# Turning the residual-stream tiles on VectorE instead of TensorE in a two-layer decoder trunk

## The edit

The transposes of finished chunks in the stages out, down and ple0 are taken from TensorE. VectorE makes them with the transpose of 32x32 blocks that the `up` chunks had already: 16 instructions of 32 partitions per chunk, four after each of its slots 3 to 6, from `h` into the buffer `sg`. ScalarE then rounds `sg` to the high part at slot 7, and VectorE writes the low part at the end of slot 7. The `up` chunks use the same functions, and so move from slots 4 to 7, 8 and 9 to slots 3 to 6 and 7. The chunks of the attention inputs, xb and yb are still turned by TensorE.

```diff
-    resid = Kind("resid", "v", 2, True)
+    resid = Kind("resid", "v", move=True)
...
-        ple = Kind("ple", "v", 0 if last else 2, True)
+        ple = Kind("ple", "v", move=not last)
...
 # ScalarE
+            def round_tiles(q, i, r):
+                if not q.kinds[r].move:
+                    return
+                c = column(q, i, r)
+                hi = X[q.dst][0]
+                act.wait_ge(tiles_turned, move_no(q, i, r))
+                if q.gain is None:
+                    ins = nc.scalar.activation(tiles_of(hi, c), sgT, ACT.Copy)
+                else:
+                    for k in range(4):
+                        ins = nc.scalar.activation(hi[:, 4 * c + k], sgT[:, k], ACT.Copy,
+                                                   scale=gain_ap(q.gain, 4 * c + k))
+                ins.then_inc(tiles_hi, 1)
...
                     split_slot(q, i, r, j)
-                    if (c := hid_chunk(q, i, r, j, 0)) is not None:
-                        round_hid(*c)
+                    if j == 7:
+                        round_tiles(*prev)
...
                     if j == 7 and not in_attention:
                         aftermath(*prev)
...
 # VectorE
+            def turn_tiles(q, i, r, c):
+                k = q.kinds[r]
+                if not k.move:
+                    return
+                dve.wait_ge(evac["v"], evac_no(q, i, r)[1])
+                col = column(q, i, r)
+                rows = stage[:] if k.name == "up" else h[:, :, col * CW:(col + 1) * CW]
+                src = rows.rearrange("p m (k d) -> p k m d", k=4)[:, :, :, 32 * c:32 * c + 32]
+                dst = sgT[32 * c:32 * c + 32].rearrange("p k (m t) -> p k m t", m=NT)
                 for a in range(4):
+                    ins = nc.vector.transpose(dst[:, :, :, 32 * a:32 * a + 32], src[32 * a:32 * a + 32])
                 if c == 3:
+                    ins.then_inc(tiles_turned, 1)
+
+            def split_tiles(q, i, r):
+                if not q.kinds[r].move:
+                    return
+                c = column(q, i, r)
+                hi, lo = X[q.dst]
+                dve.wait_ge(tiles_hi, move_no(q, i, r))
+                if q.gain is None:
+                    ins = nc.vector.tensor_tensor(tiles_of(lo, c), sgT, tiles_of(hi, c).bitcast(F32), ALU.subtract)
+                else:
+                    for k in range(4):
+                        ins = nc.vector.scalar_tensor_tensor(
+                            out=lo[:, 4 * c + k], in0=sgT[:, k], scalar=gain_ap(q.gain, 4 * c + k),
+                            in1=hi[:, 4 * c + k].bitcast(F32), op0=ALU.mult, op1=ALU.subtract)
+                ins.then_inc(tiles_ready, 1)
...
                     split_slot(q, i, r, j)
...
                     if j == 7 and not in_attention:
                         aftermath(*prev)
...
                     if j == 3:
                         evacuate(*prev)
-                    if prev[0].kinds[prev[2]].name == "up" and 4 <= j < 8:
-                        turn_hid(prev[0], prev[1], j - 4)
-                    if (c := hid_chunk(q, i, r, j, 1)) is not None:
-                        split_hid(*c)
+                    if 3 <= j < 7:
+                        turn_tiles(*prev, j - 3)
+                    if j == 7:
+                        split_tiles(*prev)
...
 # TensorE
-                    elif q.src == "H":
-                        pe.wait_ge(hid_ready, hid_no(q.before, (2 * j + 1) // 4))
+                    elif q.before and q.before.per_move:
+                        pe.wait_ge(tiles_ready, move_no(*maker(q.before, (2 * j + 1) // 4)))
...
-                elif k.name in ("resid", "ple"):
-                    c = 2 * i + r
-                    transpose4(lambda m, f: h[:, m, c * CW + f * P:c * CW + (f + 1) * P], t0)
```

More of the change, by code:

```diff
@@ L64, with __init__ @@
 class Kind:
-    def __init__(self, name, evac, banks=0, split=False):
+    def __init__(self, name, evac, banks=0, split=False, move=False):
         self.name, self.evac, self.banks, self.split = name, evac, banks, split
+        self.move = move
 class Phase:
@@ L111, in build_phases @@
                         gain=2 + layer, dst="A", stat=1 + 3 * layer))
-        ph.append(Phase(f"ffn{layer}", 11, (8, 8), (Kind("gate", "a"), Kind("up", "v")), "A",
+        ph.append(Phase(f"ffn{layer}", 11, (8, 8), (Kind("gate", "a"), Kind("up", "v", move=True)), "A",
                         (0, 0), (f"w_gate{layer}", f"w_up{layer}"), first_turn=True, loop=True,
@@ L123, in build_phases @@
                         stat=6 if last else 3))
-    slot, va, turn, hi = 0, {"v": 0, "a": 0}, 8, 8
+    slot, va, turn, hi, move = 0, {"v": 0, "a": 0}, 8, 8, 0
     for p in ph:
@@ L133, in build_phases @@
         p.per_hi = sum(k.banks for k in p.kinds if k.split)
+        p.move0, p.per_move = move, sum(k.move for k in p.kinds)
+        move += p.per_move * p.pairs
         p.per_v = {e: sum(k.evac == e for k in p.kinds) for e in "va"}
@@ L168, in hi_no, with move_no, maker @@
     return i * p.per_hi + (p.hi0 + sum(k.banks for k in p.kinds[:r] if k.split))
+def move_no(p, i, r):
+    return i * p.per_move + (p.move0 + sum(k.move for k in p.kinds[:r + 1]))
+def maker(p, c):
+    return (p, c, 1) if p.loop else (p, *divmod(c, 2))
 def two_before(p, i, r):
@@ L342, in trunk @@
         turned, turn_hi, turn_used = sem("turned"), sem("turn_hi"), sem("turn_used")
-        hid_turned, hid_rounded, hid_ready = sem("hid_turned"), sem("hid_rounded"), sem("hid_ready")
+        tiles_turned = sem("tiles_turned")
+        tiles_hi, tiles_ready = sem("tiles_hi"), sem("tiles_ready")
         consts, ident_ready, gmix_in = sem("consts"), sem("ident_ready"), sem("gmix_in")
@@ L420, in trunk, with tiles_of, column @@
         sgT = sg[:].rearrange("p m c -> p (m c)").rearrange("p (k t) -> p k t", k=4)
[L422 to L432, removed]
+        def tiles_of(t, c):
+            return t[:, slice(4 * c, 4 * c + 4) if isinstance(c, int) else bass.ds(4 * c, 4), :]
+        def column(q, i, r):
+            return i if q.loop else 2 * i + r
         block = ctx.enter_context(nc.Block())
@@ L567, in evacuate @@
                         if m == 0 and not (isinstance(i, int) and i == 0):
-                            act.wait_ge(hid_ready, hid_no(q, i - 1))
-                        elif m == 0 and q.name == "ffn1":
-                            act.wait_ge(hid_ready, hid_no(q, -1))
+                            act.wait_ge(tiles_ready, move_no(q, i - 1, 1))
+                        elif m == 0:
+                            act.wait_ge(tiles_ready, q.move0)
                         ins = nc.scalar.activation(sg[:, m], acc, ACT.Silu, scale=rs)
@@ L574, in evacuate @@
                             act.wait_ge(evac["v"], evac_no(q, i, r)[1] - 1)
+                        if m == 0:
+                            act.wait_ge(tiles_ready, move_no(q, i, r) - q.kinds[r].move)
                         ins = nc.scalar.activation(sg[:, m], acc, ACT.Sigmoid, scale=rs)
@@ L875, in turn_hid @@
                 for a in range(4):
-                    src = stage[32 * a:32 * a + 32].rearrange("p m (k d) -> p k m d", k=4)[:, :, :, 32 * c:32 * c + 32]
-                    dst = sgT[32 * c:32 * c + 32].rearrange("p k (m t) -> p k m t", m=NT)[:, :, :, 32 * a:32 * a + 32]
-                    ins = nc.vector.transpose(dst, src)
+                    ins = nc.vector.transpose(dst[:, :, :, 32 * a:32 * a + 32], src[32 * a:32 * a + 32])
                 if c == 3:
-                    ins.then_inc(hid_turned, 1)
@@ L898, in aftermath @@
                 k = q.kinds[r]
-                col = i if q.loop else 2 * i + r
+                col = column(q, i, r)
                 t0 = turn_no(q, i, r)
[L901 to L904, removed]
+                if k.banks:
                     for b in range(k.banks):
```

## The program it belongs to

```python
for i in range(DEPTH):                                   # DEPTH = 2
    xn = rmsnorm(h, g_mix[i])
    mix = attn_mixer(xn, ...) if i % 2 == 0 else rglru_mixer(xn, ...)   # ends in "@ w_out"
    h = h + mix
    h = h + swiglu(rmsnorm(h, g_ffn[i]), w_ffn_gate[i], w_ffn_up[i], w_ffn_down[i])
    gate = sigmoid(rmsnorm(h, g_ple[i]) @ w_ple_gate[i])
    h = h + gate * (p[i] @ w_ple_proj[i])
return rmsnorm(h, g_final)

def swiglu(xn, wg, wu, wd):
    return (silu(xn @ wg) * (xn @ wu)) @ wd
```

## Baseline

| what | value |
|---|---|
| time, median of 3 runs | 2416.05 us (2415.53 to 2416.96) |
| the profiled execution, its own time | 2417.63 us |
| span of its profile | 2415.9 us |
| TensorE matmul busy | 2388.0 us, 99% |
| VectorE busy | 1460.8 us, 60% |
| ScalarE busy | 1135.9 us, 47% |
| mean granted TensorE clock | 0.998 |
| DMA, mean over the span | 184 GB/s |

### Profiler output for the unedited kernel

One profiled execution on the slowest core, in us unless ns is written; L12 is line 12 of the kernel. 1 busy time (PEld: TensorE's weight loads), 2 busy tenths in 40 slices (PEclk: granted clock), 3 DMA queues, 4 the chain that ended last, 5 costly groups with the idle time before them and its releaser, 6 DMA issues.

```text
span 2415.9 us, 29342 instructions
## 1 busy us (share of the span) xinstructions
PE 2388.0 (99%) x10908; PEld 1975.0 (82%) x10908; DVE 1460.8 (60%) x1963; ACT 1135.9 (47%) x1467; POOL 3.2 (0%) x17
## 2 busy tenths in 40 slices
PE   8999999999999999999999999999999999999997
PEld 7888778888888888888887888888888888888886
DVE  5545666567666676444566687557666676544455
ACT  5425555544444444444454575454444444444454
POOL 0000000000000000000000000000000000000000
PEclk9999999999999999999999999999999999999999
DMA  7744445666666666655557455666666666555564
GB/s 220 234 120 120 124 135 175 183 195 189 198 192 192 194 190 197 192 191 190 186 192 233 138 161 175 190 186 191 195 194 191 192 190 198 193 192 190 190 207 137
DMA packets 234042, 443.86 MB, mean 184 GB/s; under 512 B 16184, under 2 KB 21344, under 8 KB 233824
## 3 DMA queue, kind: packets, MB, share of 16 engines
q1 hardware_dynamic: 233904, 442.62, 60.0%
q10 hardware_dynamic: 48, 0.02, 0.0%
HBM read 440.49 MB, written 2.10 MB: 183 GB/s over the span
## 4 chain that ended last, share of the span: by engine, by line
PE 97%; DVE 1%; DMA 1%; ACT 1%; issue 0%; ACTq 0%; DVEq 0%
PE ps L1327 31%; PE ps L1329 30%; PE ps L1328 30%; PE ps L1281 2%; PE ps L1538 1%; PE ps L1451 1%; DMA raw<-in_w_in_rec_dram 1%; PE ps L1382 1%; PE ps L1463 0%; PE ps L1488 0%; DVE w_lo L801 0%; ACT w_hi L553 0%; PE ps L1490 0%; PE ps L1489 0%; DMA h<-in_x_dram 0%
## 5 line engine op out<-in xcount | busy, mean ns | idle before, releaser
L801 DVE TENSOR_TENSOR w_lo<-raw,w_hi 128x1024 fp32r<-128x1024 f32 x820 | 998.3, 1220 | 868.2 <-ACT w_hi L553 863.6
L553 ACT ACTIVATE w_hi<-raw 128x1024 fp32r<-128x1024 f32 x820 | 862.0, 1054 | 1058.5 <-PE ps L1329 1033.5
L1327 PE MATMUL ps<-w_hi,xa_hi 128*128 128x512 f32 x1664 | 647.9, 389 | 0.0
L1329 PE MATMUL ps<-w_hi,xa_lo 128*128 128x512 f32 x1664 | 647.4, 389 | 0.0
L1328 PE MATMUL ps<-w_lo,xa_hi 128*128 128x512 f32 x1664 | 647.3, 389 | 0.0
L1328 PEld LDWEIGHTS ps<-w_lo,xa_hi 128*128 128x128 f32 x1664 | 312.4, 188 | 64.8
L1329 PEld LDWEIGHTS ps<-w_hi,xa_lo 128*128 128x128 f32 x1664 | 312.4, 188 | 64.8
L1327 PEld LDWEIGHTS ps<-w_hi,xa_hi 128*128 128x128 f32 x1664 | 312.4, 188 | 64.4
L1327 PE MATMUL ps<-w_hi,xb_hi 128*128 128x512 f32 x864 | 349.5, 405 | 5.7 <-DVE xb_lo L864 2.3
L1329 PE MATMUL ps<-w_hi,xb_lo 128*128 128x512 f32 x864 | 338.4, 392 | 0.0
L1328 PE MATMUL ps<-w_lo,xb_hi 128*128 128x512 f32 x864 | 337.7, 391 | 0.0
(11 more groups left out here) (201 smaller groups left out, 1028.7 us busy)
## 6 DMA issues: line engine op xcount, KB each, us to landing
raw<-in_w_ffn_gate_dram SPq DMA_DIRECT2D x176, 512.0 KB, 4.4
raw<-in_w_ffn_up_dram SPq DMA_DIRECT2D x176, 512.0 KB, 4.3
raw<-in_w_ffn_down_dram SPq DMA_DIRECT2D x176, 512.0 KB, 3.8
raw<-in_w_in_attn_dram SPq DMA_DIRECT2D x88, 512.0 KB, 3.7
raw<-in_w_ple_gate_dram SPq DMA_DIRECT2D x64, 512.0 KB, 4.4
raw<-in_w_in_rec_dram SPq DMA_DIRECT2D x64, 512.0 KB, 3.7
raw<-in_w_out_attn_dram SPq DMA_DIRECT2D x32, 512.0 KB, 4.1
raw<-in_w_out_rec_dram SPq DMA_DIRECT2D x32, 512.0 KB, 4.0
```

The lines of the kernel that those rows point to most:

```text
L553: nc.scalar.activation(w_hi[:, s, 0:n], raw[:, s, 0:n], ACT.Copy).then_inc(hi_ready, 1)
L801: nc.vector.tensor_tensor(w_lo[:, s, 0:n], raw[:, s, 0:n], w_hi[:, s, 0:n].bitcast(F32), ALU.subtract).then_inc(lo_ready, 1)
L1327: nc.tensor.matmul(o, xh[:, k, tok], w_hi[:, s, wk], start=(k == 0), stop=False)
L1329: ins = nc.tensor.matmul(o, xl[:, k, tok], w_hi[:, s, wk], start=False, stop=(k == nkt - 1))
```

## Forecast, written ahead of the run

TensorE was taken to bound the kernel, with 97% of the chain of waits. Removed turns (-17.5 us) and stage-change waits (+24 us) gave +6.5 us, plus half a microsecond for clock: 2423 us, range 2414 to 2432.

## Timing with the edit

The kernel now needs 0.97% more time.

The changed kernel took 2438.45 us (median of 4 runs, 2437.09 to 2441.38), the kernel before 2415.79 us beside it; the ratio is estimated at 1.0097, 95% interval 1.0079 to 1.0114. It is slower by 22.7 us. The profiled execution took 2441.38 us, its span is 2439.7 us (2415.9 before), and the mean granted clock fell from 0.998 to 0.992.

A forecast was written before the change was run, and what follows sets the result against it.

The forecast's parts named there:

- The direction: Whole kernel: net +6.5 us, slower; chance of slower by over 0.2% put at 0.63.
- taking the turn off TensorE gives 17.5 us: 20 column chunks in out0, down0, ple0, out1, down1 lose eight transposes each, about 0.87 us per chunk.
- 24 us was forecast: Waits at five stage changes: 6.0 us at ple0 to xb, 3.9 at out0 to ffn0, 4.75 at the other three.
- the longest waits may cost some clock as well; I add half a microsecond for that: At the longest stage-change waits: TensorE's granted clock may fall, as to 0.78 after the last matmuls; half a microsecond added.
- Inside a stage that fits: Within a stage, 7 us of VectorE transposes fit beside eight weight splits of 1.23 us in a 21.8 us chunk.
- the sum: Whole kernel: -17.5 us for removed turns, +24 us for stage-change waits, net +6.5, plus half a microsecond for clock.
- The time on the other side: Stage changes: mean square and low parts overlap better, waits 2 us each, 2408.5 us; faster by over 0.2% given 0.12.

## Afterwards

### Why the prediction was wrong

**The direction and its reason were right.** It said that taking the turn off TensorE gives 17.5 us, and that the five stage changes cost more than that, since slot 6 of the next stage's first chunk needs tiles that now come later. The trace after shows 18.1 us given (20 turns of 0.9 us) and five waits of 26.3 us in all where 24 us was forecast: 4.1 us at out0 to ffn0 (forecast 3.9), 5.0 us at three changes (4.75), 7.1 us at ple0 to xb (6.0).

**The main cause of the 22.7 us** is these five waits together with the slow clock behind them: the five slots that wait (slot 6 behind each change of stage) became 38.1 us longer, against 18.1 us given. Two runs show that it is this and, but for some 4 us in ple0, no general load on VectorE. With only the last chunk of each stage turned on TensorE again, and the other 15 chunks on VectorE, the kernel took 2403.87 us, against 2415.01 us for the kernel before beside it, and the five slots were as short as before the change. With the low parts written ahead of the mean square, as before the change, and nothing else moved, the waits shrank from 26.3 to 11.5 us and the kernel took 2417.86 us, the same as the kernel before within the interval of the measurement (0.9998 to 1.0018). So more than half of the waiting came from the order of two pieces of VectorE's program at slot 7, and the rest from the turn itself, which takes 11.0 us at ple0 to xb because its four parts alternate with weight splits.

**The step that failed is the clock: "the longest waits may cost some clock as well; I add half a microsecond for that".** It was about 11 us. The granted clock was 0.50 at every one of the five waits, for 3.4 to 10.2 us each, at four of them in part within the wait itself, and products that start every 0.23 us started every 0.43 us. With extra products that kept TensorE busy through the waits, and the tiles about as late, the clock stayed at full and the kernel took 2426.27 us, 12.2 us less; the five slots lost 10.9 us less. The clock's two levels are 2.4 GHz (1.00) and 1.2 GHz (0.50). The Trainium skill, page "TensorE: Matmul & The Clock Gate", section "What's actually happening", lists the lower one as the state of an idle array. The trace agrees at four of the waits: 1.00 in the last stretch with matmuls, 0.50 when the engine had stood for 2.6 to 4.3 us. At the fifth, from down1 to ple1, the clock fell 0.1 us after a wait of 5.0 us had ended.

Two places in the profile before should have warned. At the kernel's end the mean clock of the 5 us behind the last matmuls was 0.78; this the prediction used. A wait of 2.24 us in xb it did not use: the clock fell to 0.50 behind it, for 3.4 us. In the lines of before, the wait, a stretch behind it, and the stretch at the end:
```profile
1324.55 0.50 PE L1327 MATMUL ps<-w_hi,xb_hi 128*128 128x512 f32 x1 [2.24 <-DVE w_lo L801]
...
1326.00:1327.00 1.00, 1.00 (x4) 0.80 (x3) 1.00 (x1) 0.96 (x1) 0.00 (x0) 0.50 0.82 295
...
2405.00:2410.00 5.00, 0.00 (x0) 0.00 (x0) 3.74 (x8) 4.08 (x7) 0.00 (x0) 0.78 0.05 20
```
Five waits of 3.9 to 6.0 us were forecast, and the clock behind them was priced at next to nothing.

**A smaller miss: "Inside a stage that fits".** It did in out and down, where the slots with a turn on VectorE took 2.72 us like all others. In ple0 seven slots became 4.4 us longer in all. There ScalarE, whose program rounds the turned tiles ahead of the next weights, stood 6.29 us until the turn was done (1271.9 to 1278.2), and four weight splits then came in a row; TensorE waited 1.10 us for one of them. That reading is from the trace alone; no run took it apart. With the last chunk of each stage back on TensorE, which leaves the three turns inside ple0 on VectorE, 3.1 us of the 4.4 remained: this fits the reading but does not show it.

**What the sum lacked otherwise nearly cancels.** Two slots of xb became 2.9 us shorter, because the kernel before had a wait of 2.2 us for a weight split there, with a slow clock behind it; and 1.6 us came at the start of the profiled execution, ahead of the first changed instruction, and is not of the change. From the forecast of +7 us to the +23.8 us of the profiled execution the clock thus makes 11 us, ple0 4.4 us and the longer waits 2.3 us; the rest comes to -1 us.

The time on the other side that the prediction named, 2408.5 us with waits of 2 us each, needs the low parts ahead of the mean square. With that order four of the waits were 1.9 us and one 4.0 us, 11.5 us in all. What kept the time at 2417.86 us were 5.4 us that the five slots lost beyond these waits, most of it slow clock at two of the changes, and 4.0 us in ple0.

### What to carry to other kernels

Work taken off the bounding engine paid here only where its result was not needed soon: move it for the chunks inside a stage, and keep the short road for the last chunk, which the next stage waits for. Price that road by its whole chain through the other engines in the order of their programs, for what stands between (here a mean square, 2.3 to 3.2 us at each change) is added in full. A wait of 4 to 7 us on TensorE cost its length and then a stretch at half clock: here 11 us on top of 26.

### What was not expected of the hardware

- Waits of the same length were followed by a slow clock at one place and not at others: in the kernel that writes the low parts ahead of the mean square TensorE waited 1.88 us at four stage changes; at out0 to ffn0 the clock fell to 0.50 when it was already working again, at the other three it stayed at 1.00. Stretches of 1 us of that kernel at out0 to ffn0, where the wait ended at 470.90, and at down0 to ple0:
```profile
470.00:471.00 1.00, 0.10 (x1) 0.14 (x2) 0.96 (x4) 0.47 (x2) 0.00 (x0) 1.00 0.73 248
471.00:472.00 1.00, 1.00 (x4) 0.83 (x5) 0.19 (x2) 0.94 (x2) 0.00 (x0) 0.80 0.58 221
472.00:473.00 1.00, 1.00 (x4) 0.72 (x4) 0.69 (x1) 1.00 (x2) 0.00 (x0) 0.50 0.00 0
```
```profile
1192.00:1193.00 1.00, 0.30 (x1) 0.30 (x2) 0.80 (x4) 0.98 (x3) 0.00 (x0) 1.00 0.94 301
1193.00:1194.00 1.00, 1.00 (x6) 0.81 (x5) 0.17 (x1) 0.99 (x3) 0.00 (x0) 1.00 0.30 115
```
  The same holds from one execution to the next: a wait of 2.31 us at the start of out0, untouched by any of the changes, stands in the traces of all five kernels, and the clock fell to 0.50 behind it in this one alone (from 359.0 to 362.4), which made that slot 1.2 us longer. So one wait of this kind can't be priced from its length alone.
- For a chunk of 256 by 512 the turn cost TensorE 0.9 us (8 transposes) and VectorE 7.0 us (16 of 436 ns), and VectorE's was still the better place for 15 of 20 chunks. The Trainium skill, page "VectorE: DVE Perf Modes", section "Rules for kernel authors", advises for a transpose of 128x128: "Use TensorE if PSUM dest is OK". Here that was right for the chunks at the end of a stage and not for the others: the kernel with both took 2403.87 us, against 2415.01 us with all 20 chunks on TensorE.
